# Output projection: the last four units in 256-column pieces for the second half, and half of a gate row's matmuls moved into the MLP

### What is the reference?

```python
sh1, sc1, gt1, sh2, sc2, gt2 = split(silu(c) @ ada_w + ada_b, 6)
h = rms_norm(x, norm_mix_g) * (1.0 + sc1) + sh1
y = (silu(g) * rms_norm(o)) @ w_out          # o: retention(h); w_out is 2048 x 1024
x = x + (1.0 + gt1) * y
h = rms_norm(x, norm_mlp_g) * (1.0 + sc2) + sh2
x = x + (1.0 + gt2) * (square(relu(h @ w1)) @ w2)   # w1 1024 x 4096, w2 4096 x 1024
return rms_norm(x, final_norm_g)
```

### What does the change do?

In the output projection the last four units now do their second 512 columns as two pieces of 256 columns, each in a bank of its own (4 and 6) and started afresh. The sum of the first twelve units for that half, in bank 1, is gated and added to `x` by DVE ahead of the rest. Each piece is then gated and added to that. ACT squares the first half and the two pieces, and two small DVE operations add the three sums. The function for pieces is now shared with the end of the MLP, where the four units now signal one by one in the second piece. Of the second gate row, the matmul of the first half of the columns stays in place, and that of the second half is issued behind the fourth unit of the first MLP block; ACT reads the row later (block 1, unit 2 instead of block 0, unit 5). The shift columns go to bank 3.

```diff
--- before.py
+++ after.py
@@ -293,6 +293,7 @@
         o_sq = sb("o_sq", [P, 3, HEADS])
         x_sq = sb("x_sq", [P, 2, 4])
         x2_sq = sb("x2_sq", [P, 4])
+        x1_sq = sb("x1_sq", [P, 4])
         ident = sb("ident", [P, P])
         ones = sb("ones", [P, P])
         ones_r = sb("ones_r", [P, P], F32R)
@@ -324,7 +325,7 @@
         o_squared, o_mean, o_scale, z_made = sem("o_squared"), sem("o_mean"), sem("o_scale"), sem("z_made")
         zt_done, zt_hi, zt_read = sem("zt_done"), sem("zt_hi"), sem("zt_read")
         y_done, y2_done = sem("y_done"), sem("y2_done")
-        y_gated, x1_made, x1_squared, x1_sum, x1_scale = sem("y_gated"), sem("x1_made"), sem("x1_squared"), sem("x1_sum"), sem("x1_scale")
+        y_gated, x1_made, x1_squared, x1_sum, x1_scale, x1_begun, x1_part = sem("y_gated"), sem("x1_made"), sem("x1_squared"), sem("x1_sum"), sem("x1_scale"), sem("x1_begun"), sem("x1_part")
         diag_made, h2_turned, h2_made, h2_hi, h2_read = sem("diag_made"), sem("h2_turned"), [sem("h2_made_dve"), sem("h2_made_act")], sem("h2_hi"), sem("h2_read")
         relu_made, hid_made, hid_turned, hid_hi, hid_read = sem("relu_made"), sem("hid_made"), sem("hid_turned"), sem("hid_hi"), sem("hid_read")
         y2_gated, x2_made, x2_squared, x2_sum, x2_scale, out_made = (sem("y2_gated"), sem("x2_made"), sem("x2_squared"),
@@ -354,12 +355,13 @@
         U_BANKS = [0, 1, 7, 6, 5, 2, 3, 4]
         V_BANKS = [0, 1, 7, 6]
         Z_BANKS = [5, 2, 3, 4]
-        SC2_BANK, SH2_BANK = 7, 4
+        SC2_BANK, SH2_BANK = 7, 3
         H2_BANKS = [3, 7, 7, 7, 6, 6, 6, 6]
         HID_BANKS = [(0, 1), (3, 4)]
         HID_T_BANKS = [5, 2]
         Y2_BANKS = [7, 6]
         LAST_BANKS = [0, 1]
+        Y_LAST_BANKS = [4, 6]
         LAST_COLS = [slice(HALF, HALF + HALF // 2), slice(HALF + HALF // 2, D)]
 
         def half(n):
@@ -719,9 +721,9 @@
 
 
             weights_hi(W_MLP, 2)
-            for n in range(2):
+            for n, cols in enumerate([half(0)] + LAST_COLS):
                 act.wait_ge(x1_made, n + 1)
-                act.activation(x1n[:, half(n)], x1[:, half(n)], ACT.Square, accum_out=x_sq[:, 0, n:n + 1]).then_inc(x1_squared, 1)
+                act.activation(x1n[:, cols], x1[:, cols], ACT.Square, accum_out=x1_sq[:, n:n + 1]).then_inc(x1_squared, 1)
             weights_hi(W_MLP + 2, 2)
             act.wait_ge(mods2_done, 3)
             def h2_high(j):
@@ -761,7 +763,7 @@
                 for kt in range(KT):
                     if (i, kt) >= (0, 4):
                         split_hi(mlp_unit(i, kt))
-                    if (i, kt) == (0, 5):
+                    if (i, kt) == (1, 2):
                         gate_row(1, (5, 2), gate2)
                     if kt == 4 and i and MLP_ORDER[i - 1][0] == 1:
                         hidden(MLP_ORDER[i - 1][1])
@@ -1117,21 +1119,31 @@
 
             dve.wait_ge(row_read, 1)
             dve.wait_ge(late_in, 16)
-            for n in range(2):
+            dve.wait_ge(unit_used, through(("w", W_OUT + VT - 5)))
+            v.tensor_tensor(bank[1][:, :], bank[1][:, :], gate1[:, half(1)], ALU.mult).then_inc(y_gated, 1)
+            dve.wait_ge(y_gated, 1)
+            v.tensor_tensor(x1[:, half(1)], bank[1][:, :], x_own[:, half(1)], ALU.add).then_inc(x1_begun, 1)
+
+            dve.wait_ge(y_done, 1)
+            v.tensor_tensor(bank[0][:, :], bank[0][:, :], gate1[:, half(0)], ALU.mult).then_inc(y_gated, 1)
+            dve.wait_ge(y_gated, 2)
+            v.tensor_tensor(x1[:, half(0)], bank[0][:, :], x_own[:, half(0)], ALU.add).then_inc(x1_made, 1)
+            for n, cols in enumerate(LAST_COLS):
+                y = bank[Y_LAST_BANKS[n]][:, 0:HALF // 2]
                 if n == 0:
-                    dve.wait_ge(y_done, 1)
+                    dve.wait_ge(y_done, 2)
                 else:
                     dve.wait_ge(unit_used, through(("w", W_MLP - 1)))
-                v.tensor_tensor(bank[n][:, :], bank[n][:, :], gate1[:, half(n)], ALU.mult).then_inc(y_gated, 1)
-                dve.wait_ge(y_gated, n + 1)
-                v.tensor_tensor(x1[:, half(n)], bank[n][:, :], x_own[:, half(n)], ALU.add).then_inc(x1_made, 1)
-
-            def row_rms(row, squared_sem, sum_sem):
-                dve.wait_ge(squared_sem, 2)
-                v.scalar_tensor_tensor(x_sq[:, row, 2:3], x_sq[:, row, 0:1], D * EPS, x_sq[:, row, 1:2], ALU.add, ALU.add)\
-                    .then_inc(sum_sem, 1)
-
-            row_rms(0, x1_squared, x1_sum)
+                v.tensor_tensor(y, y, gate1[:, cols], ALU.mult).then_inc(y_gated, 1)
+                dve.wait_ge(y_gated, n + 3)
+                dve.wait_ge(x1_begun, 1)
+                v.tensor_tensor(x1[:, cols], y, x1[:, cols], ALU.add).then_inc(x1_made, 1)
+
+            dve.wait_ge(x1_squared, 2)
+            v.scalar_tensor_tensor(x1_sq[:, 3:4], x1_sq[:, 0:1], D * EPS, x1_sq[:, 1:2], ALU.add, ALU.add).then_inc(x1_part, 1)
+            dve.wait_ge(x1_squared, 3)
+            dve.wait_ge(x1_part, 1)
+            v.tensor_tensor(x_sq[:, 0, 2:3], x1_sq[:, 3:4], x1_sq[:, 2:3], ALU.add).then_inc(x1_sum, 1)
 
             dve.wait_ge(mod_cols_done, 2)
             v.tensor_tensor(shifts[:, 1, :], bank[SH2_BANK][:, 0:KT], adab[SH2], ALU.add).then_inc(mods2_done, 1)
@@ -1196,7 +1208,10 @@
                     dve.wait_ge(x2_squared, 2)
                     v.scalar_tensor_tensor(x2_sq[:, 3:4], x2_sq[:, 0:1], D * EPS, x2_sq[:, 1:2], ALU.add, ALU.add).then_inc(x2_part, 1)
                 y2 = bank[LAST_BANKS[n]][:, 0:HALF // 2]
-                dve.wait_ge(y2_done, n + 2)
+                if n == 0:
+                    dve.wait_ge(y2_done, 2)
+                else:
+                    dve.wait_ge(unit_used, mlp_last(2, BLOCKS - 1))
                 v.tensor_tensor(y2, y2, gate2[:, cols], ALU.mult).then_inc(y2_gated, 1)
                 dve.wait_ge(y2_gated, n + 3)
                 dve.wait_ge(x2_begun, 1)
@@ -1388,35 +1403,30 @@
                     last = product(bank[b][:, :], stationary(n), unit_cols(unit, half(n)), start, stop or (stop_second and n == 1))
                 last.then_inc(unit_used, 1)
 
-            def last_units(units, banks, stationary, done):
-
-                for n, b in enumerate(banks):
-                    for i, unit in enumerate(units):
-                        if n == 0:
-                            wait_split(unit)
-                        last = product(bank[b][:, :], stationary(i), unit_cols(unit, half(n)), False, i == len(units) - 1)
-                        if n == 0 and i == len(units) - 1:
-                            last.then_inc(done, 1)
-                        if n:
-                            last.then_inc(unit_used, 1)
-
-            def last_pieces(units, stationary):
+            def last_pieces(units, stationary, first_bank, banks, done):
 
                 for i, unit in enumerate(units):
                     wait_split(unit)
-                    last = product(bank[Y2_BANKS[0]][:, :], stationary(i), unit_cols(unit, half(0)), False, i == len(units) - 1)
-                last.then_inc(y2_done, 1)
-                for b, cols in zip(LAST_BANKS, LAST_COLS):
+                    last = product(bank[first_bank][:, :], stationary(i), unit_cols(unit, half(0)), False, i == len(units) - 1)
+                last.then_inc(done, 1)
+                for piece, (b, cols) in enumerate(zip(banks, LAST_COLS)):
                     for i, unit in enumerate(units):
                         last = product(bank[b][:, 0:HALF // 2], stationary(i), unit_cols(unit, cols), i == 0, i == len(units) - 1)
-                    last.then_inc(y2_done, 1)
+                        if piece and i < len(units) - 1:
+                            last.then_inc(unit_used, 1)
+                    if piece == 0:
+                        last.then_inc(done, 1)
+                last.then_inc(unit_used, 1)
 
             def own_h(kt):
                 return lambda n: lambda x: h_own[:, x, kt, :]
 
+            def mod_row_half(acc_row, banks, i):
+                return mm(bank[banks[i]][:, :], ones[:, :], acc_row[:, half(i)], start=True, stop=True)
+
             def mod_row(acc_row, banks):
                 for i in range(2):
-                    last = mm(bank[banks[i]][:, :], ones[:, :], acc_row[:, half(i)], start=True, stop=True)
+                    last = mod_row_half(acc_row, banks, i)
                 last.then_inc(row_done, 1)
 
             def mod_cols(acc_row, b):
@@ -1515,7 +1525,7 @@
             def mix_out(ks):
                 for k in ks:
                     pe.wait_ge(zt_read, k // 4 + 1)
-                    token_rows(("w", W_OUT + k), (0, 1), lambda n: lambda x: zt[:, x, k, :], k == 0, k == VT - 1)
+                    token_rows(("w", W_OUT + k), (0, 1), lambda n: lambda x: zt[:, x, k, :], k == 0, False, k == VT - 5)
 
             head_outputs(0, range(4))
             head_outputs(1, range(4))
@@ -1529,12 +1539,13 @@
             pe.wait_ge(mod_added, summed_through(("mod", SC2, KT - 1)))
```

(9 more changed lines are left out.)

### What did one profiled run look like?

One profiled execution on the slowest core, in us unless ns is written; L12 is line 12 of the kernel. 1 busy time (PEld: TensorE's weight loads), 2 busy tenths in 40 slices (PEclk: granted clock), 3 DMA queues, 4 the chain that ended last, 5 costly groups with the idle time before them and its releaser, 6 DMA issues.

```text
span 373.8 us, 4970 instructions; the slowest of 8 cores (371.3 to 373.8 us)
## 1 busy us (share of the span) xinstructions
PE 356.3 (95%) x1820; PEld 292.9 (78%) x1820; DVE 306.8 (82%) x398; ACT 214.5 (57%) x306; POOL 44.3 (12%) x35
## 2 busy tenths in 40 slices
PE   0999999999999999999999999999999999999993
PEld 0887777888888877899888888788877888888883
DVE  0567675989999999937999599599969998898885
ACT  1666343520013667656722298688479996987942
POOL 0102000085433910000000000120000000000000
PEclk9999999999999999999999999999999999999997
DMA  7999998713669999999799999679999999999911
GB/s 189 326 337 339 335 314 273 258 68 122 181 200 269 331 338 343 338 307 343 203 304 336 324 350 304 228 199 305 336 343 343 316 325 328 354 345 304 313 57 56
DMA packets 29052, 104.52 MB, mean 280 GB/s; under 512 B 3490, under 2 KB 3618, under 8 KB 28900
## 3 DMA queue, kind: packets, MB, share of 16 engines
q1 hardware_dynamic: 28228, 102.54, 84.1%
q0 software_dynamic: 368, 1.31, 1.2%
q10 hardware_dynamic: 432, 0.36, 0.3%
HBM read 103.67 MB, written 0.52 MB: 279 GB/s over the span
## 4 chain that ended last, share of the span: by engine, by line
PE 51%; issue 28%; DVE 16%; DMA 2%; ACT 1%; POOL 1%; POOLq 0%; ACTq 0%; DVEq 0%
PE bank L1219 13%; PE bank L1221 13%; PE bank L1220 12%; DVE wsplit L786 4%; PE bank L1459 4%; DVE sc_sum L931 3%; DVE gt_sum L931 3%; PE bank L1243 3%; DMA vecs<-vec_in 2%; PE bank L1270 2%; DVE krot L956 1%; PE bank L1470 1%; DVE scratch L958 1%; PE bank L1259 1%; DVE scratch L957 1%
## 5 line engine op out<-in xcount | busy, mean ns | idle before, releaser
L527 ACT ACTIVATE wsplit<-stage 128x1024 fp32r<-128x1024 f32 x51 | 52.8, 1060 | 60.5 <-DMA stage<-weights_in 40.4
L786 DVE TENSOR_TENSOR wsplit<-stage,wsplit 128x1024 fp32r<-128x1024 f32 x51 | 63.2, 1268 | 8.6 <-ACT wsplit L527 8.3
L1219 PE MATMUL bank<-xt,wsplit 128*128 128x512 f32 x128 | 51.4, 401 | 0.8 <-DVE xt L857 0.8
L1221 PE MATMUL bank<-xt,wsplit 128*128 128x512 f32 x128 | 49.9, 390 | 0.0
L1220 PE MATMUL bank<-xt,wsplit 128*128 128x512 f32 x128 | 49.9, 390 | 0.0
L786 DVE TENSOR_TENSOR wsplit<-mlp_stage,wsplit 128x1024 fp32r<-128x1024 f32 x31 | 35.9, 1218 | 0.8 <-ACT wsplit L527 0.8
L527 ACT ACTIVATE wsplit<-mlp_stage 128x1024 fp32r<-128x1024 f32 x31 | 31.3, 1057 | 2.2 <-PE bank L1221 2.1
L1219 PEld LDWEIGHTS bank<-xt,wsplit 128*128 128x128 f32 x128 | 24.0, 188 | 7.6 <-issue 1.8
L1221 PEld LDWEIGHTS bank<-xt,wsplit 128*128 128x128 f32 x128 | 24.0, 188 | 5.2
L786 DVE TENSOR_TENSOR wsplit<-rows_stage,wsplit 128x1024 fp32r<-128x1024 f32 x23 | 27.2, 1220 | 0.7 <-ACT wsplit L527 0.2
L1220 PEld LDWEIGHTS bank<-xt,wsplit 128*128 128x128 f32 x128 | 24.1, 188 | 4.4
(11 more groups left out here) (204 smaller groups left out, 760.2 us busy)
## 6 DMA issues: line engine op xcount, KB each, us to landing
stage<-weights_in SPq DMA_DIRECT2D x51, 512.0 KB, 11.3
mlp_stage<-weights_in SPq DMA_DIRECT2D x31, 512.0 KB, 18.1
stage<-mod_in SPq DMA_DIRECT2D x23, 512.0 KB, 11.6
rows_stage<-weights_in SPq DMA_DIRECT2D x23, 512.0 KB, 16.8
keys_stage<-mod_in SPq DMA_DIRECT2D x11, 512.0 KB, 14.2
zt_stage<-weights_in SPq DMA_DIRECT2D x11, 512.0 KB, 10.6
stage<-xtok_in SPq DMA_DIRECT2D x7, 512.0 KB, 13.9
x_stage<-weights_in SPq DMA_DIRECT2D x6, 512.0 KB, 9.1
```

The lines of the kernel that those rows point to most:

```text
L527: act.activation(split_part(s, 0), staged_unit(p), ACT.Copy).then_inc(hi_made, 1)
L786: return v.tensor_tensor(into, value, high.bitcast(F32), ALU.subtract)
L1219: mm(into, stationary(0), moving(0), start=start, stop=False)
L1221: return mm(into, stationary(1), moving(0), start=False, stop=stop)
```

### What were the times without the change?

| what | value |
|---|---|
| time, median of 3 runs | 376.0 us (375.31 to 376.45) |
| the profiled execution's own time | 375.64 us |
| its span, slowest core (all cores) | 373.8 us (371.3 to 373.8) |
| granted TensorE clock, share of full speed, by core | 0.995 to 0.998 |
| busy share PE / DVE / ACT / POOL | 95% / 82% / 57% / 12% |

### What was expected?

The prediction took DVE's nearly saturated queue to bound the hand-over from output projection to MLP. Later diagonal 1.5 us plus moved gate half 0.5 us made 2.0 us, carried to the end: 378.0 us, range 376.8 to 378.9 us.

### What happened to the run time?

New time over old: 1.009, so slower.

The changed kernel takes 379.6 us (median, lowest 378.9) against 376.0 us. Against the kernel before the ratio is 1.009, 95% interval 1.0074 to 1.0107, so it is slower by about 3.4 us (2.8 to 4.0). Two of the five executions behind the 379.6 were disturbed; the ratio leaves them out, and by it the time is 379.4 us.

What follows compares the result with a forecast made beforehand.

Steps and rivals of the forecast that it cites:

- later diagonal: At the hand-over from output projection to MLP, the diagonal and the transposes waiting for it come about 1.5 us later.
- the moved gate half: Second gate half, placed ahead of the fifth MLP unit, adds about 0.5 us to a TensorE that hardly waits afterwards.
- DVE's full queue: DVE, nearly saturated before the last product, ends last; its added operations end about 1.6 us after the square's earlier start.
- The square and what follows it: After DVE's last pieces, the narrower square, 0.42 against 0.63 us, gives back 0.1 to 0.2 us.
- the pieces cheaper on TensorE: In the output projection, the pieces cost TensorE less, but this does not help since DVE ends last; no size given.
- a gap ahead of the fifth MLP unit: About 0.4 us beyond TensorE's normal step, where the weight load had 0.67 us idle; the second gate half fills it.
- in the shadow of that wait: Second gate half, about half of 1.96 us, was hidden in TensorE's wait for the diagonal at the hand-over.
- the halved filler: Less TensorE filler work before the diagonal is made; claimed not to help, since DVE ends last.
- The other side that the prediction named: DVE arrives over 1 us earlier, hand-over shortens about 1 us, gate half costs 0.5: about 375.5 us.

### Why was the prediction wrong?

**Slower: right, by a mechanism that explains only a part.** It forecast 378.0 us (376.8 to 378.9) from 1.5 us of later diagonal and 0.5 us for the moved gate half. Measured was 379.6 us, ratio 1.009 (1.0074 to 1.0107), or 3.4 us more than before. The main cause of the miss is a term that the sum lacks: TensorE's granted clock fell to half at the hand-over and stayed there for nearly 7 us, which cost 2.35 us on the core that ended last. Part of it was hidden in the total, since the term for the diagonal was 0.5 us too large. The direction was not luck: with the clock held by a filled wait, the same kernel is still slower than before by 1.7 us (0.9 to 2.4), near the 2.0 us of the forecast.

**DVE's full queue sets the hand-over: right, oversized.** The prediction read from DVE's lack of idle time that four wide operations and four of half width, in place of four wide ones, would delay the diagonal. Leaving the two added wide operations out shortened the stretch from the first shift column to the first transpose from 4.46 to 3.15 us, which shows it. On the time up to the first transpose the size was 1.0 us and not 1.5: counted from DVE's first gate multiply to the first transpose it is 6.11 us after and 5.11 us before. Every step was taken as 0.72 us (0.46 for half width), the step between two operations of which the second waits for the first. One that needs nothing of its forerunner followed after 0.61 us and, at half width, 0.34 us. The square and what follows it gave back 0.23 us, a little more than thought. The Trainium skill, "VectorE: DVE Perf Modes", section "The DRAIN you can't avoid", says that a Vector operation starts only when the pipeline of the one in front is empty, and earlier if it is not held; the 0.61 us, behind an operation shown as 0.69 us, agrees with the earlier start. The prediction also called the pieces cheaper on TensorE. They were not: 24 steps of 0.12 us stand in place of 12 of 0.227 us, 0.16 us more. With the pieces alone the kernel came out at 1.0031 (1.0017 to 1.0046), or 1.2 us; cores took 373.7 us in the mean against 372.7.

**The moved gate half costs 0.5 us where it lands: about right.** The prediction set 0.4 us of a gap ahead of the fifth MLP unit against its 1 us. In the traces of cores whose clock held, the second matmul of that unit comes 8.8 to 8.9 us after the first transpose with the half in front of it and 8.5 us without, so the gap took a little more than thought and about 0.35 us was left. The spans say 0.5 us (373.2 against 372.7 us, with the half moved and nothing else changed, cores whose clock held) and 0.6 us (374.3 against 373.7 us, with the pieces as well and the wait filled).

**Taking it out of the wait is free: wrong, and this is the step that failed.** The prediction called the second gate half "in the shadow of that wait" and the halved filler no help, and so counted its removal as zero. The runs show that it had been what kept TensorE's clock up. After the projection's last product TensorE now runs sixteen one-column matmuls, one gate half, and nothing for 1.66 us. On 18 of 24 cores the granted clock was lowered; in the trace of the slowest core it falls inside the wait from 1.0 to 0.5 (2.4 to 1.2 GHz) and comes back some 7 us later. The sixteen transposes take 3.78 instead of 2.05 us, and the way to the moved half 10.08 instead of 7.73 us. That is 2.35 us on this core, and 2.2 to 2.4 us on the six of eight cores that lost the clock in this execution. Filling the wait with a needless copy of the first gate half, with the same DVE chain and the same banks, brought the kernel from 1.009 to 1.0044 (1.0024 to 1.0065) of the time before, that is 377.7 us and inside the forecast range, and no core of 32 had a lowered clock. That shows the main cause of the miss. Its size for the whole kernel is less sure than on one core: 1.7 us, by the intervals 0.7 to 2.7. Over all runs the count is plain. In the three kernels with one gate half between the last product and the transposes, 81 of 152 cores had a mean clock of 0.993 or less; in the three with two, 1 of 208.

The sum as measured: 0.85 us longer stretch (4.46 - 3.61), 0.16 us for the pieces on TensorE, 0.35 us for the moved half and 2.35 us for the clock, 3.7 us; the ratio allows 2.8 to 4.0.

**The two parts work together.** The move alone lowered the clock on 38 of 56 cores and gave a ratio of 1.0044 (1.0029 to 1.0058); the pieces alone lowered it on none of 40, although TensorE waited as long (0.77 against 0.80 us). In the cores traced, the low clock lasted from about 271.5 to some point before 275 us with the move alone, and from 273.2 to 280 us with both, and its price was 1.56 us against 2.35 us. The times of the kernels don't settle it: the parts alone add up to 2.8 us and both took 3.4 us, which the intervals can't tell apart. The other side that the prediction named, a DVE that arrives a microsecond earlier, didn't come about: on all eight cores DVE came to its first gate multiply without idle time, 1.65 to 1.69 us ahead of TensorE's first shift column against 1.50 to 1.55 us before.

**What stays open.** Which of two cores with the same schedule loses its clock isn't explained. In the changed kernel the two cores that kept it waited 1.61 and 1.62 us and the six that lost it 1.63 to 1.67 us; with the move alone two cores lost it after 0.80 us while six kept it after 0.80 or 0.81 us. Why the low clock lasts longer with both parts is open too, and so is the place where it fell in the kernel without DVE's two added wide operations (25 of 72 cores), since no such core was traced. The Trainium skill, "TensorE: Matmul & The Clock Gate", section "What's actually happening", says that a monitor gates TensorE's clock to half by its recent activity, and that the point of change varies since what it looks at isn't tied to the kernel's start. The two levels and the mix of cores agree with that; no run here tests the second statement.

### What carries over to other kernels?

Before work is taken from an engine's waiting time because it is free there, ask what the engine has left in that stretch. On TensorE, matmuls in a wait can be what holds the clock, so price their removal with the rows after the wait read at half the clock. Look at the granted clock core by core first, since the slowest core sets the time and one mean hides it. On an engine whose queue has no gap ahead of a hand-over, every operation added in order to finish sooner delays the hand-over by its own step, here 1.31 us for two.

### What did the runs show of the hardware that was not expected?

- The granted clock fell to 0.5 without a long idle time: after sixteen one-column matmuls, one gate half and 0.80 us of waiting, with the gate half moved and nothing else changed. With a second gate half in the stretch and 0.77 us of waiting, and DVE's pieces beside it, no core of 40 had a lowered mean clock.
- With a wait of only 0.3 us, and one gate half, 25 of 72 cores still had a lowered mean clock, with spans 1.8 us longer in the mean (374.55 against 372.72 us); where in the run it fell was not traced.
- The low clock did not end with the wait. In the changed kernel it lasted from about 273.2 to 280 us on core 5, although TensorE was at work again from 274.28 us.
